# Three pairs of gathered rows in flight, another routing order, and a fourth buffer for an expert's first 128 result rows

## The chip, the cores and the metric

The kernel runs on the 8 cores of one Trainium2 chip, one batch row of the input on each core, with no exchange between the cores. The time is device microseconds of the slowest core, and a lower one is better. Each core has TensorE (PE in the rows), VectorE (DVE), ScalarE (ACT), GpSimd (POOL) and SyncE (SP), and 16 DMA engines. Two kinds of queue feed the DMA engines here: SP and ACT issue plain transfers, POOL issues those that cast and those that gather or scatter rows by an index.

## What is computed

One layer of a streaming encoder. The first half (sparse attention and pooling, merged through gates) is not touched by the change. The second half, for 2048 tokens of 1024 values per core, is a mixture of 32 experts of which each token uses two:

```python
h = h + merged @ w_out
u = rmsnorm(h, norm2_g)
g_logits = u @ w_gr + b_gr                 # 4 groups, the best one is taken
e_logits = u @ w_er + b_er                 # 8 experts per group, the best two are taken
top_v, top_i = top_k(e_logits[best group], 2)
gate = softmax(g_logits)[best group] * softmax(top_v)
y = sum over the token's two experts e of
        gate[e] * ((silu(u @ w_gate[e]) * (u @ w_up[e])) @ w_down[e])
out = rmsnorm(h + y, final_g)
```

## The kernel before

Five stages follow one another, and each engine has its own program for each: reading and projecting the input, attention, gates (line 1305 to 1337), routing, experts, and the last stage (line 1939 on). A core keeps 2048 tokens as 16 tiles of 128 rows.

**Conversion.** From the attention stage on, POOL also issues 96 transfers that read one third of an expert's weights each, cast it to bf16 and write it to a table in HBM (`convert`, line 950). Transfer number i waits until transfer i - `CONV_DEEP` has landed; `CONV_DEEP` is 8.

**Routing.** `pe_route`, `act_route`, `dve_route` and `pool_route` walk the 16 tiles in the order `WALK`; t is the step, u a tile that is some steps behind. For each tile TensorE multiplies the merged rows by w_out (16 matmuls, line 1668), VectorE adds the result to h (two adds, line 1571), ScalarE takes the sum of squares (line 1433), and VectorE the reciprocal of its root (line 1555). Then the row is scaled and multiplied by the second norm's vector `gbc[1]`. For tiles with an even t VectorE does that in one instruction (line 1562). For tiles with an odd t ScalarE scales into the one buffer `t32` (line 1427) and POOL multiplies (line 1419). ScalarE writes the normed rows to `u_rows` in HBM, TensorE transposes them (line 1676) and computes the 36 router logits (line 1684), and VectorE adds the bias into `lg_all` (line 1575).

The choice of experts is made for two halves of the tiles: the first half (g = 0) once the logits of 8 tiles are there, between the work on the later tiles, nine steps per t (`first_routing`), the second half (g = 1) after everything. A half has 30 small steps of VectorE (`dve_route_half`): steps 0 to 21 give `hot`, the experts of each token as ones; steps 22 to 25 give operands for the placing; steps 26 to 29 read the rank of each token within its expert. TensorE computes the ranks (`pe_ranks`): one matmul with a triangular matrix (line 1631), for the second half 8 more that add the totals of the first half (line 1634), and 7 that add the tiles ahead (line 1638). Then VectorE makes 16 selectors per half (`pick_rows`, line 1544) and TensorE places the rows with two matmuls for each (`pe_place`, lines 1648 and 1649). `routing_end` (16 steps, ('end', 0) to ('end', 15)) turns the placed numbers into `idx_g`, the rows to gather, and `idx_s`, the rows to scatter to. Each expert has room for 192 rows; steps 0 to 2 test whether one has more, and the result `flag` chooses a dense way for all cores that need it, which these inputs do not take.

**Experts.** They go in pairs. For pair i POOL issues three gathers (`pull`, line 1715): the first 128 rows of either expert, and a third one with 64 more rows for each. They land in `xg[i % 2]`, so two pairs are in flight. TensorE transposes the three (`pe_turn`, line 1766) while it works on the pair before. For each expert x it then does the gate and the up product, 16 matmuls each (`pe_gate_up`, line 1790), and the down product of the expert before, 8 matmuls in two parts (`pe_down`, line 1807). ScalarE and VectorE copy the results of an expert's first 128 rows to one of three buffers (`ysb[y % 3]`) and those of the other 64 to one of two, and POOL scatters them to `y_rows` in HBM (`push`, lines 1723 and 1730). POOL's order for even x is: pull the pair x/2 + 2, then push the expert x - 1. SP loads the weights of expert x + 4 (1.5 MB in two transfers) when TensorE is done with those of expert x (four buffers, lines 1380 and 1383). The weights of experts 0 to 2 are loaded during routing, those of expert 3 at its end. Nothing computes an order of the work here: each engine's program is written out, and semaphores join them.

## Time and profile before

| | us |
|---|---|
| median of 3 runs | 1257.82 |
| lowest and highest | 1255.53, 1258.66 |
| the profiled execution, its own time | 1254.57 |
| span of its slowest core (core 3) | 1253.0 |
| spans of the 8 cores | 1230.0 to 1253.0 |

| Stage on core 3 | from | to |
|---|---|---|
| reading and attention | 0 | 627 |
| gates | 627 | 798 |
| routing | 798 | 915 |
| experts | 915 | 1163 |
| last stage | 1163 | 1253 |

Busy shares of the span are TensorE 77%, VectorE 61%, ScalarE 53% and POOL 41%. The profile is of one execution, and all rows are of core 3, the slowest one. In the rows "us" is the time since the core's first instruction. A wait is given as idle time and the instruction or transfer that ended it. "issue" is time for which the profile shows nothing to wait for. The clock column (PEclk) is the granted clock of TensorE, where 1.00 is 2.4 GHz and 0.50 is 1.2 GHz.

### The profile page before, as it was taken

What the parts mean: (1) busy time and instruction counts of PE and PEld (TensorE: products, weight loads), DVE (VectorE), ACT (ScalarE), POOL (GpSimd) and SP (SyncE); (2) the same over time, 40 slices, a digit from 0 to 9 for tenths busy, and PEclk for the clock granted to TensorE, in tenths of its full rate; (3) what the DMA queues carried; (4) which work ended last, traced back from release to release, by engine and by line L of the source; (5) the groups of instructions that cost most, each with busy time, mean ns of one, the idle gap of its engine ahead of it and who ended that gap; (6) DMA issues with size and microseconds to landing.
All of it is one profiled execution on the core that took longest, in us unless ns stands there. A gap on an engine that the chain in (4) does not pass through costs nothing.

```text
span 1253.0 us, 22954 instructions; the slowest of 8 cores (1230.0 to 1253.0 us)
## 1 busy us (share of the span) xinstructions
PE 970.5 (77%) x7254; PEld 558.1 (45%) x7254; DVE 759.3 (61%) x1255; ACT 669.6 (53%) x1022; POOL 508.1 (41%) x925
## 2 busy tenths in 40 slices
PE   2789678699899999999799999897466887789000
PEld 1554342345454445556444444343255655566000
DVE  3557467889999999988333333356632323224695
ACT  5844666488989898878622222365223433333243
POOL 1118677666766656467411100022034334332132
PEclk9999876789999999999999999998669889889555
DMA  9602457657566666689996440262249899997894
GB/s 202 158 2 34 59 76 100 100 94 101 90 99 104 87 101 103 101 108 118 131 174 98 61 75 1 94 230 107 84 144 322 293 302 323 320 320 250 260 397 164
DMA packets 72141, 187.53 MB, mean 150 GB/s; under 512 B 16696, under 2 KB 28472, under 8 KB 65872
## 3 DMA queue, kind: packets, MB, share of 16 engines
q0 software_dynamic: 49136, 87.35, 41.5%
q1 hardware_dynamic: 18272, 86.05, 21.1%
q10 hardware_dynamic: 4608, 12.58, 2.5%
q8 instruction: 63, 1.03, 0.3%
q14 instruction: 62, 0.51, 0.2%
HBM read 222.93 MB, written 88.08 MB: 248 GB/s over the span
## 4 chain that ended last, share of the span: by engine, by line
PE 53%; issue 11%; DMA 11%; ACT 9%; DVE 8%; POOL 5%; another core or an unknown queue 1%; SPq 1%; ACTq 0%; POOLq 0%; DVEq 0%
PE ps L1316 9%; PE ps L1790 5%; DMA R<-u_rows,R 5%; PE ps L1102 5%; PE ps L1083 4%; PE ps L1085 4%; PE ps L1044 4%; ACT R L1133 3%; PE ps L1807 3%; DMA R<-y_rows 3%; PE ps L1668 3%; DMA R<-x 3%; PE ps L1305 2%; PE ps L1310 2%; PE ps L1029 2%
## 5 line engine op out<-in xcount | busy, mean ns | idle before, releaser
L1239 DVE TENSOR_SCALAR_CACHE_REDUCE R<-R 128x272 bf16<-128x272 f32 (+13 forms) x240 | 335.3, 1425 | 33.9 <-POOL R L992 31.1
L1172 ACT ACTIVATE R<-ps,R 128x1024 bf16<-128x1024 f32 x152 | 168.4, 1120 | 45.9 <-PE ps L1085 36.2
L1133 ACT ACTIVATE R<-ps 128x800 bf16<-128x800 f32 (+14 forms) x176 | 144.1, 845 | 29.1 <-PE ps L1029 19.4
L1904 DVE COPY R<-ps 128x512 f32<-128x512 f32 x64 | 44.2, 690 | 130.2 <-PE ps L1807 100.9
L1083 PE MATMUL ps<-R 128*128 128x512 bf16 x304 | 115.8, 381 | 1.2 <-DVE R L1250 0.4
L1316 PE MATMUL ps<-R 128*128 128x512 bf16 x512 | 116.1, 380 | 0.0
L1085 PE MATMUL ps<-R 128*128 128x512 bf16 x304 | 115.6, 380 | 0.0
L988 POOL TENSOR_SCALAR R<-R 128x1 f32<-128x1 f32 x240 | 77.3, 322 | 89.9 <-DVE R L1239 85.3
L1044 PE MATMUL ps<-R 128*128 128x400 bf16 (+14 forms) x352 | 97.8, 368 | 18.7 <-ACT R L1133 13.1
L1790 PE MATMUL ps<-R 128*128 128x192 bf16 x1024 | 104.6, 260 | 8.0 <-issue 7.2
L1335 DVE TENSOR_TENSOR R<-R,ps 128x512 f32<-128x512 f32 x64 | 43.9, 688 | 103.1 <-ACT R L1325 70.9
L1790 PEld LDWEIGHTS ps<-R 128*128 128x128 bf16 x1024 | 91.1, 103 | 31.8 <-issue 24.1
L992 POOL TENSOR_SCALAR R<-R 128x1 f32<-128x1 f32 x225 | 86.1, 383 | 39.6 <-POOL R L988 38.1
L1102 PE MATMUL ps<-R 128*128 128x129 bf16 x1216 | 92.7, 220 | 5.3 <-ACT R L1172 4.2
L1102 PEld LDWEIGHTS ps<-R 128*128 128x128 bf16 x1216 | 76.0, 98 | 30.2 <-issue 24.0
L1316 PEld LDWEIGHTS ps<-R 128*128 128x128 bf16 x512 | 50.3, 98 | 61.0 <-issue 1.0
L1807 PE MATMUL ps<-R 128*128 128x512 bf16 (+1 forms) x256 | 71.6, 404 | 7.5 <-ACT R L1869 6.7
L1723 POOL DMA_INDIRECT y_rows<-R x32 | 31.7, 992 | 112.2 <-DVE R L1904 51.7
L1029 PE MATMUL ps<-R 32*128 32x400 bf16 (+14 forms) x352 | 62.8, 369 | 6.8 <-ACT R L1133 3.8
L1325 ACT ACTIVATE R<-ps 128x512 f32<-128x512 f32 x32 | 19.1, 598 | 88.5 <-PE ps L1316 88.5
L1715 POOL DMA_INDIRECT R<-u_rows,R x48 | 49.4, 1028 | 39.5 <-DVE R L1621 24.8
L1869 ACT COPY R<-ps 128x512 f32<-128x512 f32 x64 | 37.4, 585 | 51.7 <-PE ps L1807 44.4
(205 smaller groups left out, 1764.3 us busy)
## 6 DMA issues: line engine op xcount, KB each, us to landing
R<-expert_bf SPq DMA_DIRECT2D x32, 1024.0 KB
R<-x SPq DMA_DIRECT2D x32, 512.0 KB, 5.9
expert_bf<-w_eg POOLq DMA_DIRECT2D x32, 512.0 KB, 6.4
expert_bf<-w_eu POOLq DMA_DIRECT2D x32, 512.0 KB, 6.6
expert_bf<-w_ed POOLq DMA_DIRECT2D x32, 512.0 KB, 6.6
R<-expert_bf SPq DMA_DIRECT2D x32, 512.0 KB
R<-y_rows SPq DMA_DIRECT2D x16, 1024.0 KB, 26.2
out<-R ACTq DMA_DIRECT2D x16, 512.0 KB, 8.7
```

The lines of the kernel that those rows point to most:

```text
L992: pool.tensor_scalar(out=mids[:, n:n + 1], in0=dds[:, n - 1:n], scalar1=Wc[:, n:n + 1], scalar2=mids[:, n - 1:n], op0=ALU.subtract, op1=AL ...
L1029: last = pe.matmul(wide[:, 512 * i:512 * i + c1 - c0], lhsT=iqT_all[32 * a_:32 * a_ + 32, g_, 128 * j:128 * (j + 1)], rhs=ikT[32 * a_:32 * ...
L1044: last = pe.matmul(banks[PSS][:, 0:c1 - c0], lhsT=diag2[p % 2][:, h, :], rhs=rbuf[ITEM_AT[(p, k)] % 2][:, i, 0:c1 - c0], start=(h == 0), s ...
L1083: pe.matmul(o, lhsT=cnT[:, kc0:kc0 + 128], rhs=qabs2[p % 2][:, 4 * q:4 * q + 4, :], start=True, stop=False)
L1085: last = pe.matmul(o, lhsT=mask, rhs=mk_ap(ident_bf, 0, [[pstep(ident_bf), 128], [0, 4], [1, 128]]), start=False, stop=True)
L1102: done = pe.matmul(acc[:, c0:c0 + 129], lhsT=pT[g // 2 % 2][:, h0:h0 + 128], rhs=ckeys[:, KEYS[p][ci], 0:129], start=False, stop=last and ...
L1133: act.activation(out=rbuf[at % 2][:, :, 0:c1 - c0], in_=v3(pairs[plan.place[('index', p, k)]][:, 0:1024], 512)[:, :, 0:c1 - c0], func=AF.R ...
L1172: act.activation(out=pT[n % 2], in_=pairs[plan.place[('logit', n)]][:, 0:1024], func=AF.Exp, scale=ATTN_SCALE, bias=negsh[:, p % 2:p % 2 + ...
L1239: dve.tensor_scalar(out=junk2[p % 2][:, 0:S], in0=score3[p % 3][:, 0:S], scalar1=mids[:, n - 1:n], scalar2=None, op0=ALU.is_ge, op1=ALU.ad ...
L1316: last = pe.matmul(banks[set_ + 2 + i][:, 0:512], lhsT=wt[:, kc, n4 * 128:(n4 + 1) * 128], rhs=uT[:, kc, c0:c0 + 512], start=(kc == 0), st ...
L1790: last = pe.matmul(banks[2 + 2 * (x_ % 2) + i][:, CAP * fh:CAP * (fh + 1)], lhsT=wbuf[x_ % 4][:, c_:c_ + 128], rhs=xTm[x_ % 4][:, kc, :], ...
L1807: last = pe.matmul(banks[6 + hh][lo:hi, 0:512], lhsT=hd[:, f, t0:t1_], rhs=wt[:, c_:c_ + 512], start=(f == 0), stop=(f == 1))
```

## The change

Four things are changed.

1. **Gathers.** `xg` gets a third set of three buffers, in memory that w_out and the squares held during routing. At the start POOL pulls pairs 0, 1 and 2, and for an even x it pulls the pair x/2 + 3. The first pull now waits also for the last w_out product and the last square, since it writes where their operands were. SP loads the weights of expert 3 only after the three gathers of pair 0 have landed.
2. **Routing.** Tiles 12 and 14 are now normed by ScalarE and POOL (as the odd ones), and tile 15 by VectorE. TensorE does the first half's ranks after the w_out product of the next tile, and not ahead of it. The 8 matmuls with the totals of the first half are issued after the first half's last placing, before the second half's logits are complete. In `routing_end` the three steps for the overflow test stand behind the one that gives `idx_g`, and the first pull waits for ('end', 7) where it waited for ('end', 10).
3. **Result buffers.** The first 128 rows of a result go to one of four buffers, and the fourth is `gbc[1]`.
4. **Conversion.** `CONV_DEEP` is 6. The semaphores that this frees are used by the new buffers.

The core of the diff; renamed waits at the end of the stage and in the dense way are left out:

```diff
+        xg.append([carve_at('R2', 28672, BF16, [P, D]), carve_at('R2', 30720, BF16, [P, D]), carve_at('R3', 32768, BF16, [P, D])])
...
-        ysb = [carve_at('R3', 12288 + 4096 * i, F32, [P, D]) for i in range(5)]
+        ysb = [carve_at('R3', 12288 + 4096 * i, F32, [P, D]) for i in range(5)] + [gbc[1]]
+        yfirst, yrest = [ysb[i] for i in (0, 1, 2, 5)], ysb[3:5]
...
-        CONV_DEEP = 8
+        CONV_DEEP = 6
...
+        X2_DVE = [0, 2, 4, 6, 8, 10, NT - 1]
+        X2_POOL = [t for t in range(NT) if t not in X2_DVE]
...
             w.wait_ge(s_ovf, 1)
+            for q in range(3):
+                w.wait_ge(d_xg[q], 16)
             load_gu_w(sp, 3)
             load_d_w(sp, 3)
...
-            if g == 1:
-                for j in range(NH, NT):
-                    pe.matmul(rkb, lhsT=ones_m, rhs=mk_ap(hot, 32 * j, [[pstep(hot), 128], [0, NH], [1, 32]]),
-                              start=False, stop=False)
...
+        def pe_first_totals(pe, w):
+
+            for j in range(NH, NT):
+                pe.matmul(banks[RKB][:, 0:256], lhsT=ones_m, rhs=mk_ap(hot, 32 * j, [[pstep(hot), 128], [0, NH], [1, 32]]),
+                          start=(j == NH), stop=False)
...
+                if t == NH + 6:
+                    pe_ranks(pe, w, 0)
+                elif t == NH + 7:
+                    for n in range(5):
+                        pe_place(pe, w, 0, n)
...
+                if t == NH + 7:
+                    for n in range(5, 14):
+                        pe_place(pe, w, 0, n)
+                elif t == NH + 8:
+                    for n in range(14, NT):
+                        pe_place(pe, w, 0, n)
+                    pe_first_totals(pe, w)
...
-                if i >= 2:
-                    w.wait_ge(s_turn, 3 * (i - 2) + q + 1)
-                pool.indirect_dma_start(out=xg[i % 2][q], out_offset=None, in_=urow_d,
+                if i >= 3:
+                    w.wait_ge(s_turn, 3 * (i - 3) + q + 1)
+                pool.indirect_dma_start(out=xg[i % 3][q], out_offset=None, in_=urow_d,
...
-                w.wait_ge(rv_t.sem, rv_t.at[('end', 10)])
+                w.wait_ge(rv_t.sem, rv_t.at[('end', 7)])
...
-                pull(pool, w, 0)
-                pull(pool, w, 1)
+                w.wait_ge(s_join, 2 * NT)
+                w.wait_ge(s_hsq, NT)
+                for i in range(3):
+                    pull(pool, w, i)
             for x_ in range(x0, x1):
-                if x_ % 2 == 0 and x_ // 2 + 2 < N_EXP // 2:
-                    pull(pool, w, x_ // 2 + 2)
+                if x_ % 2 == 0 and x_ // 2 + 3 < N_EXP // 2:
+                    pull(pool, w, x_ // 2 + 3)
```

How TensorE's instructions stand around the ranks of the first half. In these listings ps is the accumulation memory, R any of the arenas in SBUF, and the line numbers are those of the listing's own kernel. Before:

```order
L1684 MATMUL ps<-R 128x36 x7
L1631 MATMUL ps<-R 128x256 [waits s_route_set,s_routing]
L1638 MATMUL ps<-R 128x224
L1638 MATMUL ps<-R 128x192
L1638 MATMUL ps<-R 128x160
L1638 MATMUL ps<-R 128x128
L1638 MATMUL ps<-R 128x96
L1638 MATMUL ps<-R 128x64
L1638 MATMUL ps<-R 128x32
L1668 MATMUL ps<-R 128x512 [waits s_add]
```

In the changed kernel, where 1670 is the w_out product, 1683 the transposes, 1691 the logits, and 1638 and 1641 are the ranks:

```order
L1691 MATMUL ps<-R 128x36 x7
L1670 MATMUL ps<-R 128x512 [waits s_add]
L1670 MATMUL ps<-R 128x512 x7
L1670 MATMUL ps<-R 128x512 [waits s_add]
L1670 MATMUL ps<-R 128x512 x7
L1638 MATMUL ps<-R 128x256 [waits s_route_set,s_routing]
L1641 MATMUL ps<-R 128x224
```

The ranks have moved behind the next tile's w_out product.

TensorE at the end of routing, from the last logits to the ranks of the second half, before:

```order
L1684 MATMUL ps<-R 128x36 [waits s_logits]
L1684 MATMUL ps<-R 128x36 x7
L1684 MATMUL ps<-R 128x36 [waits s_ut2,s_logits]
L1684 MATMUL ps<-R 128x36 x7
L1631 MATMUL ps<-R 128x256 [waits s_routing]
L1634 MATMUL ps<-R 128x256 x8
L1638 MATMUL ps<-R 128x224
```

And in the changed kernel, from the last placing of the first half (1657, 1658) on, where 1648 is the matmuls with the first half's totals:

```order
L1657 MATMUL ps<-R 128x64 [waits s_pick]
L1658 MATMUL ps<-R 128x64
L1648 MATMUL ps<-R 128x256 x8
L1683 MATMUL ps<-R 128x128 [waits s_x2_even,s_ut2]
L1683 MATMUL ps<-R 128x128 x7
L1691 MATMUL ps<-R 128x36 [waits s_logits]
L1691 MATMUL ps<-R 128x36 x7
L1691 MATMUL ps<-R 128x36 [waits s_ut2,s_logits]
L1691 MATMUL ps<-R 128x36 x7
L1638 MATMUL ps<-R 128x256 [waits s_routing]
L1641 MATMUL ps<-R 128x224
```

The eight matmuls have moved from between the second half's wait and its ranks to ahead of the last tile's transposes.

POOL's queue at the start of the experts, before:

```order
L1715 DMA R<-u_rows,R 128x1024 [waits s_routing,s_flip2,d_u_row0,d_u_row1,d_u_row2,d_u_row3,d_u_row4,d_u_row5]
L1715 DMA R<-u_rows,R 128x1024 x5
L1715 DMA R<-u_rows,R 128x1024 [waits s_turn] x3
L1723 DMA y_rows<-R 4096x1024 [waits s_routing,s_y_act,s_y_dve]
L1715 DMA R<-u_rows,R 128x1024 [waits s_turn] x3
L1723 DMA y_rows<-R 4096x1024 [waits s_y_act,s_y_dve]
L1730 DMA y_rows<-R 4096x1024 [waits s_y_act,s_y_dve]
```

And in the changed kernel (1726 gathers, 1734 and 1741 scatter):

```order
L1726 DMA R<-u_rows,R 128x1024 [waits s_routing,s_flip2,d_u_row0,d_u_row1,d_u_row2,d_u_row3,d_u_row4,d_u_row5,s_join,s_h_square]
L1726 DMA R<-u_rows,R 128x1024 x8
L1726 DMA R<-u_rows,R 128x1024 [waits s_turn] x3
L1734 DMA y_rows<-R 4096x1024 [waits s_routing,s_y_act,s_y_dve]
L1726 DMA R<-u_rows,R 128x1024 [waits s_turn] x3
L1734 DMA y_rows<-R 4096x1024 [waits s_y_act,s_y_dve]
L1741 DMA y_rows<-R 4096x1024 [waits s_y_act,s_y_dve]
```

Nine gathers stand ahead of the first wait for a transpose where six stood; behind them gathers and scatters stand in the same pattern as before.

## Rows read from the trace of the kernel before

**Rows 1.** Spans and mean granted clock of the cores, the slowest one.
```profile
core 3: 1253.0 us, clock 0.891
```

**Rows 2.** What TensorE waited for, experts stage: line, total us, times, longest.
```profile
PE ps L1766 <- DMA R<-u_rows,R: 22.3, 10, 10.9
```

**Rows 3.** Stretches: from:to, length, TensorE busy (x), clock, DMA share, GB/s.
```profile
915.96:922.93 6.97, 0.00 (x0) 0.50 0.87 305
...
927.00:940.00 13.00, 12.94 (x123) 0.81 0.44 135
...
1058.00:1138.00 80.00, 62.75 (x550) 0.91 0.99 324
```

**Rows 4.** DMA queues, 915 to 1165 us: packets, MB, share of 16 engines.
```profile
q1 hardware_dynamic: 8499, 46.17, 57.2%
q0 software_dynamic: 10752, 25.19, 29.6%
```

**Rows 5.** Timeline of TensorE, transposes of three pairs: start, us, instruction, idle before.
```profile
1046.26 1.14 PE L1766 MATMUL ps<-R 128*128 128x128 bf16 x16
...
1059.66 0.66 PE L1766 MATMUL ps<-R 128*128 128x128 bf16 x8
...
1136.20 0.67 PE L1766 MATMUL ps<-R 128*128 128x128 bf16 x8 [0.91 <-DMA R<-u_rows,R]
```

**Rows 6.** Timeline of TensorE, second half of routing.
```profile
868.26 0.37 PE L1631 MATMUL ps<-R 128*128 128x256 bf16 x1 [5.82 <-DVE R L1470]
...
869.22 5.92 PE L1668 MATMUL ps<-R 128*128 128x512 bf16 x16
...
879.54 3.61 PE L1668 MATMUL ps<-R 128*128 128x512 bf16 x16
...
891.12 1.05 PE L1676 MATMUL ps<-R 128*128 128x128 bf16 x8
...
902.79 1.91 PE L1634 MATMUL ps<-R 128*128 128x256 bf16 x8
```

**Rows 7.** Timeline of VectorE, the same stretch.
```profile
858.55 2.65 DVE L1470 TENSOR_TENSOR R<-R 128x64 f32<-128x64 f32 x2
...
863.81 1.28 DVE L1562 SCALAR_TENSOR_TENSOR R<-R 128x1024 bf16<-128x1024 f32 x1 [0.24 <-DVE R L1555]
...
866.31 3.92 DVE L1470 TENSOR_TENSOR R<-R 128x64 f32<-128x64 f32 x8
...
872.90 0.69 DVE L1571 TENSOR_TENSOR R<-ps,R 128x512 f32<-128x512 f32 x1 [2.59 <-PE ps L1668]
...
883.26 0.69 DVE L1571 TENSOR_TENSOR R<-ps,R 128x512 f32<-128x512 f32 x1 [1.04 <-PE ps L1668]
```

**Rows 8.** Timeline of VectorE, the second half's choice begins, and reads its ranks.
```profile
894.38 0.19 DVE L1473 TENSOR_REDUCE R<-R 128x8 f32<-128x32 f32 x1
...
905.56 0.42 DVE L1470 TENSOR_TENSOR R<-R,ps 128x256 f32<-128x256 f32 x1 [0.96 <-PE ps L1638]
```

**Rows 9.** Timeline, a row is normed by ScalarE and POOL.
```profile
857.36 1.15 ACT L1427 ACTIVATE R<-R 128x1024 f32<-128x1024 f32 x1 [0.66 <-DVE R L1555]
...
858.77 2.35 POOL L1419 TENSOR_TENSOR R<-R 128x1024 bf16<-128x1024 f32 x1 [7.25 <-ACT R L1427]
```

**Rows 10.** Timeline of VectorE, the steps that give idx_g (1616) and idx_s (1621).
```profile
913.88 0.21 DVE L1616 TENSOR_TENSOR R<-R 128x48 int32<-128x48 f32 x1
...
915.25 0.19 DVE L1621 CAST R<-R 128x48 int32<-128x48 f32 x1 [0.25 <-DVE R L1619]
```

**Rows 11.** Timeline of POOL, the first gather is issued.
```profile
915.44 1.14 POOL L1715 DMA_INDIRECT R<-u_rows,R  x1 [24.84 <-DVE R L1621]
```

**Rows 12.** Timeline of TensorE, the first gather has landed.
```profile
922.93 1.04 PE L1766 MATMUL ps<-R 128*128 128x128 bf16 x8 [10.95 <-DMA R<-u_rows,R]
```

**Rows 13.** The conversions: ns min/median/max of an issue, first and last start, landing.
```profile
L956 POOL DMA_DIRECT2D expert_bf<-w_eg x32: 526/630/662, 133.0 to 723.5; - x32
...
DMA to landing us min/median/max: 4.9/6.6/27.8
```

89 lines of the change are left out of this document (40 added, 49 removed).

## The prediction

> **What bounds the kernel now.** The spans of the cores come first, since the slowest core sets the time: it is core 3 with 1253.0 us, at a mean granted clock of 0.891 [rows 1]. The profiled execution took 1254.57 us, 3.2 us less than the median of 1257.82. I make the sum as a difference against the span and put it on the median.
>
> The change touches routing and the experts, so I read those two stages and leave the rest alone. In the experts stage the list of TensorE's waits names the gathers: 22.3 us in 10 waits, of which 10.9 us is the first one, ahead of any expert, and 11.4 us comes later [rows 2]. That looks like a price for gathers that are too late. The windows say something else. From 1058 to 1138 us the 16 DMA engines are busy 99% of the time at 324 GB/s, while TensorE waits [rows 3]. A gather that comes late because the DMA engines are full is not helped by being asked for earlier; something else is late instead. The one stretch with room is the beginning: from 927 to 940 us the DMA share is 0.44 [rows 3].
>
> How far the DMA engines bound the stage follows from the bytes. SP's queue moved 46.17 MB, the weights of 29 experts, so 1.59 MB each. POOL's queue moved 25.19 MB for 16 pairs, so 1.57 MB per pair [rows 4]. A pair of experts therefore moves 2 x 1.59 + 1.57 = 4.75 MB, which takes 14.7 us at 324 GB/s. The transposes of the pairs begin at 1046.26, 1059.66 and, five pairs later, 1136.20 us [rows 5]. So TensorE can do a pair in 13.4 us (1046.26 to 1059.66), but the last five took 15.3 us each. With no gather wait the pace would fall to 14.7 us, where the DMA engines hold it, and not to 13.4.
>
> In routing the bound is a chain that goes back and forth between VectorE and TensorE. TensorE stands 5.82 us before the first half's ranks, and the w_out product behind them takes 5.92 us where the next one takes 3.61 us [rows 6]: after the stand its clock was lower. VectorE then waits 2.59 us for that product [rows 7].
>
> **The change, part by part.**
>
> Routing up to the second half's choice. Before, VectorE's reciprocal of tile 12 ends near 863.6 us. Then come the norm of tile 12 (1.28 us), the adds of tile 13, and eight steps of 3.92 us from 866.31 us, of which the fourth gives the ranks their input [rows 7]. In the changed kernel the norm goes to ScalarE and POOL, 1.15 us and 2.35 us [rows 9], so POOL multiplies from about 864.9 to 867.3 us. The trace shows what that does to VectorE: while POOL multiplied from 858.77 us, two small steps took 2.65 us [rows 7, 9], where eight of them take 3.92 us, about 0.5 us each. So POOL's product holds small VectorE steps for its whole length, and I let it do so here: the eight steps run from 867.3 to 871.2 us, 1.0 us later than before. TensorE meanwhile does the next w_out product inside its old 5.82 us wait, so it waits for the ranks about 3 us, and the product is ready when VectorE comes to its adds. They end near 872.7 us, where before the first of the two began at 872.90 and the second at 875.25. Then four rank steps and five selectors (3.2 us) lead to 876.0, and the adds of tile 15 end at 877.6. Before, the last one ended at 883.26 + 0.69 = 883.95 us [rows 7]. That is 6.3 us gained at this point.
>
> From the last add to the second half's first step the old kernel needs 894.38 - 883.95 = 10.4 us [rows 7, 8]. In the new one, POOL's product for tile 14 (about 877.5 to 879.9 us) holds the nine selectors, which then take 1.8 us to 881.7. The reciprocal and the norm of tile 15 on VectorE end at 883.4, two more selectors at 884.0. TensorE then places, does the eight totals (1.91 us [rows 6]) to 886.0, and only then transposes tile 15. From those transposes to the first step the old kernel takes 894.38 - 891.12 = 3.3 us [rows 6, 8]. So the second half begins at 889.3 us: -5.1 us, of which I take **-5**. If POOL's two products hold nothing, 4.4 us more is gained (-9.5). If TensorE's clock stays low through the next product too (5.92 against 3.61 us, 2.3 us), it is -2.7; I go to -2.
>
> Ranks of the second half. The eight totals leave the chain, and they took 1.91 us [rows 6]. But only 0.96 us of VectorE's time was a wait for these ranks [rows 8]; before that it had steps of its own to do. So the gain is **-0.9** and cannot be 1.9. The totals' new place is in the sum above.
>
> The first gather. idx_g is given at 914.09 us, and POOL issues at 915.44, the very time at which VectorE's last step before it ends (915.25 + 0.19) [rows 10, 11]. A step costs VectorE 0.34 us here (the one at 915.25 begins four steps and 1.37 us after that at 913.88). The three test steps stood ahead of the copies that wait for the placing, so moving them brings idx_g forward by 1.0 us if none of them lay beside that wait, and by nothing if all did. In that last case, and if POOL starts only when VectorE's row of steps is over, they delay the first gather by up to 1.0 us. I take **0**, with -1.0 and +1.0 as ends. The two new waits of the first pull are for work that ended long before.
>
> A rule of the Trainium skill bears on that coincidence. The page "SBUF — State Buffer", section "Who interferes with whom", says that VectorE and GpSimd share one pair of ports under an exclusive lock; by that rule POOL's issue would lose against VectorE's steps, and the end +1.0 would hold. The trace agrees with the rule for POOL's product (2.65 us for two steps) and leaves it open for the issue.
>
> From issue to the first transpose takes 922.93 - 915.44 = 7.5 us [rows 11, 12]. From 915.96 us on expert 3's weights are loaded beside them: until 922.93 us 305 GB/s x 6.97 us = 2.1 MB was moved [rows 3], of which three gathers of 0.17 MB (25.19 / 3 / 48) are 0.5 MB and the weights 1.6. The DMA engines were busy for 0.87 of that time, so they moved 0.35 MB/us, and the weights took 4.5 us of it. The change holds them back until the gathers have landed. Ends: 0 (the 7.5 us are the gather's own) and -4.5. I take **-3**, since nearly all that was moved before the first landing was weights. Expert 3 is needed some 20 us later, so its weights still come in time, in the stretch with a DMA share of 0.44.
>
> Here the skill speaks against the change. "DMA: Bandwidth & Descriptors", section "Queues, rings and completion order", says that a DMA engine takes turns between the queues it has work for, packet by packet. By that rule the weights could delay the gathers only by about their own size, and the gain would be under 1.5 us, a sum about 2 us smaller. The row with 2.1 MB before the first landing speaks against it.
>
> Three pairs in flight. Two effects. The third pair's gathers move 0.5 MB from the full stretch into the one with room: 0.52 / 0.324 = 1.6 us. And the last five pairs can go at 14.7 in place of 15.3 us: 3.0 us. Together **-4.5**. Ends: 0, if the weights become late by what the gathers no longer are, and -9.5, if the pace could really be 13.4 us (5 x 1.9).
>
> The fourth result buffer: what it could shorten is a wait of TensorE for a scatter to land, and its list has the gathers as the only transfers it stood for; **0**. Conversion six deep: 96 transfers are spread over some 600 us (those of one kind from 133.0 to 723.5 us), one in 6 us, so the sixth one back was issued some 37 us ago; a conversion lands after 6.6 us in the median and 27.8 at the longest [rows 13]: **0**.
>
> Sum: -5 - 0.9 - 3 - 4.5 = -13.4 us. The span would be 1239.6 us, and on the median 1257.8 - 13.4 = **1244.4 us**. The last stage keeps its length.
>
> **The rivals.**
>
> A, the gather waits are worth their full price: the DMA rate gives way, the pace is 13.4 us, and the stage gives -9.5. Sum -18.4, 1239.4 us; with POOL holding nothing in routing as well, -22.8, 1235.0 us. For it: 11.4 us of waits are in the list. Against it: 99% share at 324 GB/s.
>
> B, the transfers are as they are: the first gather takes its 7.5 us alone, and a wait for weights replaces the wait for gathers. Left are routing and some of the 1.6 us: -5 - 0.9 - 1 = -7, 1251 us. For it: the full DMA engines, and that no row shows a gather alone.
>
> C, routing gives nothing either, since POOL's two extra products hold VectorE and the clock stays low (-2), with B's stage: -3, 1255 us, no measurable change.
>
> D, slower: the gathers push the weights back until every expert of the late pairs starts with a stand for weights, and after a stand TensorE runs at the low clock: 16 matmuls of the w_out product took 5.92 in place of 3.61 us after one [rows 6]. If 2 us are lost so for each of 14 experts, that is +28, less the 13.4 of the sum: about 1272 us. It decides from 7 such experts on. Against it: the weights have a lead of four buffers, and TensorE's list shows no wait for them now.
>
> **How the numbers follow.** The forecast (-10 to -17 us, 1241 to 1248) has a chance of 0.50, A 0.19, B 0.20, C 0.07, D 0.04. Leaving out D, the outer part of C and the farthest of A, the range is 1235 to 1254 us. A measurement of this kernel tells 0.3% (3.8 us) from no change, so "faster" is below 1254.0: forecast, A, nearly all of B (0.87). Same is C and a rest of B (0.09), slower D (0.04).
>
> **What would show it.** In the changed profile the second half's first step should come 4 to 6 us earlier against the start of routing, the wait for its ranks should be 0.1 us, and the two small steps beside POOL's product for tile 12 should again be long. The first transpose of gathered rows should come about 4.5 us after the first issue. The gather waits behind it should be nearly gone, with the DMA share at 0.98 or more, at 320 to 330 GB/s, and pairs at 14.7 us. Pairs at 13.4 us are A; waits at the gate product (weights) in place of those at the transposes are B or, with long first matmuls, D. The forecast is wrong if the DMA rate moves with the number of gathers in flight, or if the cores that share the memory slow each other.

## The result, and the profile after

The changed kernel takes 1250.84 us (median). The ratio of its time to that of the kernel before, measured beside it, is **0.9937, 95% interval 0.9912 to 0.9961**. On 1257.8 us that is 7.9 us less (4.9 to 11.1), where 13.4 us less was forecast. In some executions of every kernel here one die is up to some 7% slower, most often at a lower granted clock, and the ratios and e7's single time leave these out. The profiled execution took 1249.62 us, and its slowest core is again core 3, answering to [rows 1]:

```profile
core 3: 1248.1 us, clock 0.899
```

Read first what the forecast read first. The routing of core 3, VectorE and GpSimd (POOL) in order of time (start, length, engine, line, instruction, idle before it), answering to [rows 7, 9]. The same product of POOL for tile 11 began at 858.77 us before and begins at 855.80 us now, so core 3 comes into this stretch 2.97 us earlier, in a part that the change leaves alone; that is taken off below.

```profile
855.80 2.35 POOL L1426 TENSOR_TENSOR R<-R 128x1024 bf16<-128x1024 f32 x1 [7.25 <-ACT R L1434]
862.16 2.35 POOL L1426 TENSOR_TENSOR R<-R 128x1024 bf16<-128x1024 f32 x1 [4.01 <-ACT R L1434]
```

```profile
861.89 6.08 DVE L1477 TENSOR_TENSOR R<-R 128x64 f32<-128x64 f32 x8
...
885.77 0.19 DVE L1480 TENSOR_REDUCE R<-R 128x8 f32<-128x32 f32 x1
...
896.16 0.42 DVE L1477 TENSOR_TENSOR R<-R,ps 128x256 f32<-128x256 f32 x1 [0.17 <-DVE R L1477]
...
904.21 0.21 DVE L1620 TENSOR_TENSOR R<-R 128x48 int32<-128x48 f32 x1
```

The eight small steps took 3.92 us before [rows 7] and take 6.08 us now, with POOL's new product for tile 12 (862.16 us, 2.35 us) among them: 2.16 us more, nearly the product's length. The same shows in the next stretch, where POOL multiplies for tile 14 (874.47 us, 2.34 us): five selectors before it take 1.50 us, and the first two beside it 2.59.

```profile
871.33 1.50 DVE L1551 TENSOR_SCALAR R<-R 128x256 bf16<-128x256 bf16 x5
...
874.31 2.59 DVE L1551 TENSOR_SCALAR R<-R 128x256 bf16<-128x256 bf16 x2
```

Not every step of VectorE is held. Between these two, POOL multiplies for tile 13, and the steps that read the ranks run beside that product in 0.42 us each, as they do with no product beside them [rows 8]:

```profile
869.60 2.36 POOL L1426 TENSOR_TENSOR R<-R 128x1024 bf16<-128x1024 f32 x1 [5.09 <-ACT R L1434]
```

```profile
869.76 0.42 DVE L1480 TENSOR_REDUCE R<-R 128x8 f32<-128x256 f32 x1
870.28 0.42 DVE L1477 TENSOR_TENSOR R<-R,ps 128x256 f32<-128x256 f32 x1
```

The second half's choice begins at 885.77 us against 894.38 [rows 8], 8.61 us earlier and 5.6 us after the 2.97 are off. Ahead of its first step on the second ranks VectorE is idle for 0.17 us, and that behind its own last step, where it waited 0.96 us for the ranks before [rows 8].

Then the first gather, on POOL and TensorE of core 3, answering to [rows 11, 12]:

```profile
905.89 1.14 POOL L1726 DMA_INDIRECT R<-u_rows,R  x1 [29.08 <-DVE R L1625]
```

```profile
910.44 1.05 PE L1779 MATMUL ps<-R 128*128 128x128 bf16 x8 [4.79 <-DMA R<-u_rows,R]
...
915.64 2.72 PE L1803 MATMUL ps<-R 128*128 128x192 bf16 x16 [1.28 <-issue]
```

4.55 us pass from issue to the first transpose, where it was 7.5. Up to here the forecast's path holds: 9.5 us are gained on core 3 at the first transpose, without the 2.97. But the gain at the end is 7.9. What became of the rest is in the experts. TensorE's waits there, core 3 (line, what it waited for: us in total, times, longest), against [rows 2]:

```profile
PE ps L1820 <- ACT R L1882: 23.4, 15, 7.1
PE ps L1779 <- ACT R L1859: 15.6, 10, 2.4
```

and the stretch of [rows 3] from 1058 us (length, then busy time of TensorE, weight loads, VectorE, ScalarE, POOL; granted clock, DMA share, GB/s):

```profile
1058.00:1138.00 80.00, 62.60 (x550) 47.30 (x549) 24.17 (x42) 25.51 (x43) 25.67 (x26) 0.89 0.96 313
```

The gather waits are gone but for the first landings, as forecast. In their place TensorE waits 23.4 us at the down product (L1820) for ScalarE's copies of results (L1882), 6.7 us before. (The second row, 15.6 us, is transposes that wait for ScalarE's copy of the one before; it was 11.0 us.) TensorE was busy 62.75 us of these 80 before [rows 3], and is busy 62.60 us now: in this stretch deeper gathers changed the name of the wait and nothing else. The DMA share of 0.96 and the 313 GB/s lie below the 0.98 and the 320 to 330 GB/s that were to be expected. Over the whole of the full stretch, 960 to 1140 us, core 3 moved 314 GB/s before and moves 314 now:

```profile
960.00:1140.00 180.00, 143.47 (x1235) 106.36 (x1236) 55.26 (x102) 64.97 (x101) 69.77 (x69) 0.91 0.96 314
```

```profile
960.00:1140.00 180.00, 139.65 (x1256) 104.76 (x1254) 56.63 (x106) 64.29 (x102) 67.18 (x67) 0.92 0.97 314
```

On core 4, ScalarE in order of time shows what its copy waits for:

```profile
1073.16 0.58 ACT L1882 COPY R<-ps 64x512 f32<-64x512 f32 x1 [7.46 <-DMA y_rows<-R]
...
1087.56 0.58 ACT L1882 COPY R<-ps 64x512 f32<-64x512 f32 x1 [5.68 <-DMA y_rows<-R]
...
1105.05 0.58 ACT L1882 COPY R<-ps 64x512 f32<-64x512 f32 x1 [10.40 <-DMA y_rows<-R]
```

It is the 64-row result, which has two buffers, and whose earlier scatter has not landed.

### The profile page after: what moved, and what is told of

Same layout as the page of the kernel before. It is cut to its first block, busy times and chain, and to the rows that moved or that the text cites. A ratio compares the mean times of both kernels' runs of the same rounds, so it can differ in the third digit from the quotient of the medians.

```text
span 1248.1 us, 22958 instructions; the slowest of 8 cores (1221.0 to 1248.1 us)
## 1 busy us (share of the span) xinstructions
PE 957.6 (77%) x7254; PEld 553.7 (44%) x7254; DVE 759.8 (61%) x1254; ACT 668.8 (54%) x1023; POOL 512.6 (41%) x926
## 4 chain that ended last, share of the span: by engine, by line
PE 50%; DMA 13%; issue 11%; ACT 10%; DVE 8%; POOL 5%; another core or an unknown queue 2%; ACTq 0%; POOLq 0%; DVEq 0%; SPq 0%
PE ps L1318 9%; PE ps L1803 5%; PE ps L1104 4%; DMA R<-y_rows 4%; DMA y_rows<-R 4%; PE ps L1085 4%; PE ps L1087 4%; PE ps L1046 4%; PE ps L1820 3%; ACT R L1135 3%; DMA R<-w_bp 2%; PE ps L1307 2%; PE ps L826 2%; PE ps L1312 2%; PE ps L1031 2%
## 5 line engine op out<-in xcount | busy, mean ns | idle before, releaser
L1241 DVE TENSOR_SCALAR_CACHE_REDUCE R<-R 128x272 bf16<-128x272 f32 (+13 forms) x240 | 335.1, 1425 | 33.0 <-POOL R L994 30.3
L1803 PE MATMUL ps<-R 128*128 128x192 bf16 x1024 | 103.8, 257 | 11.7 <-issue 11.7
L1046 PE MATMUL ps<-R 128*128 128x400 bf16 (+14 forms) x352 | 93.8, 355 | 19.8 <-ACT R L1135 14.1
L1803 PEld LDWEIGHTS ps<-R 128*128 128x128 bf16 x1024 | 89.9, 102 | 34.7 <-issue 27.4
L1820 PE MATMUL ps<-R 128*128 128x512 bf16 (+1 forms) x256 | 70.2, 398 | 24.7 <-ACT R L1882 23.4
L1882 ACT COPY R<-ps 128x512 f32<-128x512 f32 x64 | 37.5, 586 | 74.6 <-PE ps L1820 41.1
L1726 POOL DMA_INDIRECT R<-u_rows,R x48 | 49.3, 1027 | 42.2 <-DVE R L1625 29.1
## 6 DMA issues: line engine op xcount, KB each, us to landing
out<-R ACTq DMA_DIRECT2D x16, 512.0 KB, 11.1
```

The lines of the kernel that those rows point to most:

```text
L1046: last = pe.matmul(banks[PSS][:, 0:c1 - c0], lhsT=diag2[p % 2][:, h, :], rhs=rbuf[ITEM_AT[(p, k)] % 2][:, i, 0:c1 - c0], start=(h == 0), s ...
L1241: dve.tensor_scalar(out=junk2[p % 2][:, 0:S], in0=score3[p % 3][:, 0:S], scalar1=mids[:, n - 1:n], scalar2=None, op0=ALU.is_ge, op1=ALU.ad ...
L1803: last = pe.matmul(banks[2 + 2 * (x_ % 2) + i][:, CAP * fh:CAP * (fh + 1)], lhsT=wbuf[x_ % 4][:, c_:c_ + 128], rhs=xTm[x_ % 4][:, kc, :], ...
L1820: last = pe.matmul(banks[6 + hh][lo:hi, 0:512], lhsT=hd[:, f, t0:t1_], rhs=wt[:, c_:c_ + 512], start=(f == 0), stop=(f == 1))
```

## A way of reading that the experiments need

The time is that of the slowest of eight cores, and one execution's cores differ by 20 us and more. So for each profile three things were taken from all eight cores: when the first gather is issued, how long it is from there to the first gate product (L1803), and the stage from the first gate product to the last down product (L1820). For the stage one thing has to be looked at first. The list of waits of core 3 in the changed kernel has these rows:

```profile
DVE R L1917 <- remote: 34.4, 8, 5.0
...
ACT R L1859 <- remote: 17.5, 8, 2.9
```

"Remote" is an idle time ended by nothing that the core's own records show. On cores 0 to 3 of that execution such waits come to 46 to 62 us between 900 and 1160 us, on cores 4 to 7 to 0.0. In every profile of this study the waits lie on the four cores of one die and (but for 1.4 us on one core) none on the other: in the profiles of before, the changed kernel and e1 to e8 on cores 0 to 3, in those of e9 to e12, which ran on one chip, on cores 4 to 7. e1 and e10, which are one kernel, have them on different dies, so it isn't the kernel that chooses the die, and stages are compared on the four cores without it. The price is that the slowest core, which sets the time, is mostly one of the other four.

| kernel | ratio to before, 95% | first gather issued, 8 cores | to first gate product | stage, 4 cores | TensorE waits for gathers / for result copies |
|---|---|---|---|---|---|
| before | 1 | 910.9 | 11.1 | 224.9 | 27.2 / 1.8 |
| changed | 0.9937 (0.9912 to 0.9961) | 905.4 | 9.6 | 225.8 | 0 / 30.9 |
| e5, changed again | 0.9942 (0.9918 to 0.9966) | 903.8 | 8.7 | 223.4 | 0 / 29.0 |
| e1, two pairs | 0.9900 (0.9859 to 0.9942) | 903.5 | 8.8 | 225.8 | 29.1 / 1.4 |
| e10, e1 again | 0.9959 (0.9929 to 0.9988) | 904.5 | 8.8 | 222.9 | 25.5 / 2.0 |
| e2, three pairs alone | 0.9967 (0.9935 to 0.9998) | 910.4 | 11.4 | 223.3 | 0 / 30.7 |
| e3, three rest buffers | 0.9944 (0.9911 to 0.9977) | 903.5 | 9.4 | 224.6 | 0 / 29.8 |
| e4, weights not held | 0.9925 (0.9893 to 0.9957) | 902.6 | 12.1 | 221.9 | 0 / 29.2 |
| e6, routing only | 0.9961 (0.9924 to 0.9998) | 902.4 | 12.0 | 224.5 | 28.2 / 1.5 |
| e7, no down weights | 1226.3 us, one execution | 902.8 | 9.0 | 192.7 | 0 / 7.5 |
| e8, spread | 0.9896 (0.9879 to 0.9914) | 903.0 | 9.3 | 223.1 | 29.7 / 1.6 |
| e11, e8 again | 0.9909 (0.9873 to 0.9945) | 905.6 | 8.8 | 224.6 | 30.3 / 1.5 |
| e9, old routing | 1.0015 (0.9982 to 1.0049) | 911.0 | 9.3 | 221.0 | 0 / 26.8 |
| e12, spread, all deep | 0.9916 (0.9884 to 0.9947) | 903.5 | 9.8 | 223.6 | 29.3 / 1.4 |

Times in us, medians over the cores of one profile each; the waits are those after 925 us, in the medians of the same four cores. Cores 0 and 1 of e3's profile, and 6 and 7 of e10's, have remote waits of 142 to 222 us; none of them is among the four cores of a stage, and in the other two columns they move a median by little. One kernel, profiled twice, differs by up to 2.9 us in the stage (e1 and e10), so differences of that size between kernels say nothing. In every profile TensorE also stands once, for 3 to 10 us between experts 5 and 6, where each engine reads `flag` and branches; no wait names it and it is in no column (6.1 us before and 7.0 in the changed kernel, medians over the cores).

On the other four cores, those with remote waits, the median stage was 224.2 us before, 234.6 and 228.1 us in the two profiles of the changed kernel, 223.3 us in e4, and 226 to 229 us in e1, e2, e6, e8, e9, e11 and e12. Whether the changed forms lose some 3 us there, with before profiled once, isn't shown. The last stage kept its length: from the last down product to the end it takes 93.9 us before and 94.1 us in the changed kernel, medians over the cores.

## The experiments

Four theories are told apart. Theory 1: the third pair earned nothing net, because the wait went over to the result buffers, of which there are too few. Theory 2: the forecast's sum, 4.5 us for the third pair and 3 us for the held-back weights. Theory 3: the DMA engines set the pace of the experts' stage, whichever buffer TensorE is seen waiting for, so that only an earlier start or fewer bytes move its end. Theory 4: the remote waits come from gathers issued back to back.

**The third pair undone (e1, and e10 once more).**

```
-                if i >= 3:
-                    w.wait_ge(s_turn, 3 * (i - 3) + q + 1)
-                pool.indirect_dma_start(out=xg[i % 3][q], out_offset=None, in_=urow_d,
+                if i >= 2:
+                    w.wait_ge(s_turn, 3 * (i - 2) + q + 1)
+                pool.indirect_dma_start(out=xg[i % 2][q], out_offset=None, in_=urow_d,
...
-                for i in range(3):
+                for i in range(2):
                     pull(pool, w, i)
...
-                if x_ % 2 == 0 and x_ // 2 + 3 < N_EXP // 2:
-                    pull(pool, w, x_ // 2 + 3)
+                if x_ % 2 == 0 and x_ // 2 + 2 < N_EXP // 2:
+                    pull(pool, w, x_ // 2 + 2)
```

> The changed kernel with gathers two pairs deep again (six buffers for gathered rows, the third pair asked for at expert 0); the new routing order, the held-back weights of expert 3 and the fourth result buffer stay. Theory 1 (the third pair earned nothing net: what it saved in gather waits came back as waits for the result rows and as a stand in expert 0): within 2 us of the changed kernel, so about 1249 to 1253 us, 0.993 of the kernel before; TensorE waits at L1779 for gathered rows again (5 us or more after the first pair), and its waits at the down product for L1882 shrink from 23 us to under 10. Theory 2 (the forecast's: three pairs are worth 4.5 us): 1255 us, 0.997.

> Two pairs deep in the changed kernel once more, now beside the other forms: 0.990 in its first comparison. Theory 3: the depth is worth nothing, so 0.9935 plus or minus 0.0025 as the changed kernel; if the third pair does harm, 0.989 to 0.991 again.

0.9900 and 0.9959, with intervals that overlap by less than 0.002; between them lies 0.993, against 0.9937 and 0.9942 for three pairs. So in this kernel the third pair is worth nothing that can be measured, and e1 alone would have misled: it looked like 4 us of harm. The waits moved as theory 1 had it: TensorE waits 25 to 29 us for gathers again and 1 to 2 us for result copies.

**The third pair alone (e2).** In the kernel before:

```
+        xg.append([carve_at('R2', 28672, BF16, [P, D]), carve_at('R2', 30720, BF16, [P, D]), carve_at('R3', 32768, BF16, [P, D])])
...
-        CONV_DEEP = 8
+        CONV_DEEP = 6
...
                 pull(pool, w, 1)
+                pull(pool, w, 2)
             for x_ in range(x0, x1):
-                if x_ % 2 == 0 and x_ // 2 + 2 < N_EXP // 2:
-                    pull(pool, w, x_ // 2 + 2)
+                if x_ % 2 == 0 and x_ // 2 + 3 < N_EXP // 2:
+                    pull(pool, w, x_ // 2 + 3)
```

> The kernel before with the three pairs of gather buffers alone (and the six conversion buffers whose semaphores they take); old routing order, expert 3's weights not held back, three result buffers. Theory 1: within 2 us of the kernel before, 1.000 plus or minus 0.0015. Theory 2 (the forecast's): 4.5 us faster, 0.9964. Both: the nine first gathers lie beside the weights of expert 3, so the first transpose comes 7.5 us or more behind the first gather's issue.

0.9967, so 4.1 us faster with an interval from 0.3 to 8.2 us, outside the band of theory 1 and on the forecast's number. Alone it speaks for theory 2, and e9 below, which has the third pair and more, speaks against it; the two intervals meet at a gain of 0.3 to 2.3 us. The profile shows no clear source for a gain: gather issued at 910.4, gate product 11.4 us later, stage 223.3, all within 2 us of before. The first transpose comes 7.1 us behind the issue, 6.9 before.

**A third buffer for the 64-row results (e3).** The sixth 4 KB buffer goes to these, and the first 128 rows have three again:

```
-   yfirst, yrest = [ysb[i] for i in (0, 1, 2, 5)], ysb[3:5]
+   yfirst, yrest = [ysb[i] for i in (0, 1, 2)], [ysb[i] for i in (3, 4, 5)]
```

> The changed kernel with the sixth 4 KB result buffer given to the 64-row results (three of them) and three for the first 128 rows. Theory 1 (late pairs stand because the two buffers for 64-row results wait for their scatters, 22 to 25 us each): TensorE's 23.4 us in 15 waits at the down product for ACT L1882 fall under 8 us, L1882's waits for the scatter of 10.8, 7.9 and 7.6 us are gone, and the time falls by 3 to 6 us to 1245 to 1248 us, 0.989 to 0.991 of the kernel before. Rival (the transfers as a whole are the bound in the late pairs): the wait moves to L1779's gathers or L1803's weights and the time stays at 1250 plus or minus 1.5.

The waits of ScalarE for 64-row scatters are gone, and others stand there. Core 5 of this kernel, ScalarE in order of time:

```profile
1061.85 0.59 ACT L1882 COPY R<-ps 128x512 f32<-128x512 f32 x1 [6.29 <-DMA y_rows<-R]
...
1092.38 0.59 ACT L1882 COPY R<-ps 128x512 f32<-128x512 f32 x1 [7.97 <-DMA y_rows<-R]
```

Now it is the 128-row result that waits for its scatter. TensorE's wait is 29.8 us, not under 8, and the ratio is that of the changed kernel. Theory 1 as it was written falls: a third buffer for these results doesn't change the pace. The time is the rival's, though the wait went neither to the gathers nor to the weights, where the rival had it. Its reading is that the transfers as a whole set the pace and TensorE is seen waiting for whichever of them comes last; e7 tests that.

**Expert 3's weights not held back (e4).**

```
-   for q in range(3):
-       w.wait_ge(d_xg[q], 16)
    load_gu_w(sp, 3)
```

> The changed kernel without the wait that holds expert 3's weights back until the first three gathers have landed. If the held-back weights made the first gather faster (4.55 us from issue to first transpose, 7.49 before): the first transpose comes 7 to 7.5 us behind the issue again. What that is worth at the end: by the forecast 3 us (1253); by theory 1, in which the early lead is partly given back in expert 0, 0 to 2 us (1250 to 1252).

The expectation on the first transpose missed. It still comes 4.1 us after the issue (median of eight cores; 4.0 in the changed kernel, 6.9 before). In this kernel the routing's new end alone does this: SP's weights wait for the last step of routing, which lies behind idx_g by more than before, so that on core 3 the load is issued at 907.36 us, 1.5 us or so after the first gather, and not 0.5 us after it as before. (With the old end it is the held-back weights that do it: 3.9 us in e9, which holds them, and 7.1 in e2, which doesn't.) It is the second and third gathers that pay: the gate product comes 12.1 us behind the issue, not 8.7 to 9.6. So holding the weights back is worth 2.5 to 3.4 us, at the gate product. At the end it is worth nothing that shows: 0.9925 against 0.9937 and 0.9942.

**The changed kernel again (e5).**

> The changed kernel once more, beside the kernels of this call, so that they are compared with it on one chip: 0.9937 of the kernel before, plus or minus 0.0025. Medians over the eight cores, as in its first profile: first gather issued 5 to 7 us earlier than in the kernel before; from the first gate product to the last down product 229 to 235 us by theory 1 (longer than the 225 us of the kernel before), 222 to 226 us if the first profile's 232 us was a chance of that execution.

0.9942, after 0.9937. Over all eight cores the stage is 223.7 us, not the 232.3 of the first profile; on the four cores without remote waits 223.4 and 225.8. So the 232.3 us was mostly a matter of that execution, and of its die with the remote waits.

**Routing alone (e6)** is e1 and e4 in one.

> The changed kernel with gathers two pairs deep and expert 3's weights not held back: what stays is the routing order and the fourth result buffer. Theory 3 (the 16 DMA engines, 0.91 to 1.00 busy from 960 to 1140 us in both kernels, set the pace from expert 4 on, so that only the start of the experts and not the depth of the gathers moves their end): 0.990 to 0.993 of the kernel before, the routing's 5 to 7 us less what the slower first gather costs, and 222 to 227 us from the first gate product to the last down product. Theory 2 (the forecast's: the third pair 4.5 us, the held weights 3 us): 7.5 us slower than the changed kernel, 0.9997.

0.9961 (0.9924 to 0.9998), 4.9 us faster than before. That lies between theory 3's 0.990 to 0.993 and theory 2's 0.9997, and the interval reaches both, so the time decides nothing. The stage is 224.5 us, theory 3's number, and the gate product late as in e4.

**A third of the weight bytes left out (e7).**

```
-   if x_ > 0 and x_ + 3 < N_EXP:
-       w.wait_ge(s_prj, 4 * x_)
-       load_d_w(sp, x_ + 3)
```

The waits for these loads are left out as well.

> The changed kernel without the loads of the down weights of experts 4 to 31, a third of the weight bytes (their products run on what the buffers hold, so the output is another). Theory 3 (transfers set the pace): the experts' stage (median over the cores from the first gate product to the last down product) falls from 232 us by 12 to 20 us, to the pace of TensorE at the full clock, about 13.3 us per pair, and TensorE's waits for scatters fall away with it. Theory 1 in its narrow form (buffer counts alone set the pace): it stays within 4 us of 232.

This is the one kernel that changes the stage: 192.7 us on the four cores (30 us less), 197.8 over all eight (34 us below the changed kernel's first 232.3, 26 below e5's 223.7). It is more than was expected of either theory, and in the direction of theory 3. The one execution took 1226.3 us, 27 us less than the kernel before beside it (1253.2). Core 4 of before, of the changed kernel and of e7, the stretch from 960 to 1060 us:

```profile
960.00:1060.00 100.00, 82.48 (x724) 63.16 (x737) 33.66 (x64) 40.05 (x62) 42.60 (x42) 0.91 0.99 324
```

```profile
960.00:1060.00 100.00, 81.41 (x712) 62.65 (x724) 33.57 (x64) 37.04 (x61) 42.48 (x42) 0.90 1.00 317
```

```profile
960.00:1060.00 100.00, 91.78 (x878) 71.61 (x894) 40.11 (x76) 45.89 (x73) 52.66 (x52) 0.98 0.95 311
```

Before and after, the DMA engines are 0.99 and 1.00 busy; TensorE runs 724 and 712 matmuls in 100 us. Without the down weights it does 878, at a granted clock of 0.98, which is close to its full 2.4 GHz, and the DMA engines are still 0.95 busy. TensorE's waits on core 4 say the same, in the kernel before, the changed one, e8 and e7 in turn:

```profile
PE ps L1766 <- DMA R<-u_rows,R: 22.8, 13, 3.8
```

```profile
PE ps L1820 <- DVE R L1917: 28.9, 7, 7.0
```

```profile
PE ps L1784 <- DMA R<-u_rows,R: 30.6, 9, 5.6
```

```profile
PE ps L1817 <- DVE R L1914: 5.4, 2, 3.9
```

**The gathers issued one at a time between the scatters (e8, and e11 once more).**

```
 for x_ in range(x0, x1):
-    if x_ % 2 == 0 and x_ // 2 + 3 < N_EXP // 2:
-        pull(pool, w, x_ // 2 + 3)
-    if x_ > 0:
+    if x_ % 2 == 1:
+        pull(pool, w, x_ // 2 + 3, (0,))
         push(pool, w, x_ - 1)
+        pull(pool, w, x_ // 2 + 3, (1,))
+    elif x_ > 0:
+        pull(pool, w, x_ // 2 + 2, (2,))
+        push(pool, w, x_ - 1)
```

> The changed kernel with each pair's three gathers issued one at a time between the scatters, from expert 1 on, so that nine and not twelve stand in a row at the start and never three in a row later. Theory 4 (while GpSimd issues gathers back to back, TensorE's signals reach ScalarE, VectorE and SyncE late, about 1.1 us behind the third issue): the idle times that end by remote at L1859, L1846, L1904 and L1917 fall from some 52 us (34.4 and 17.5 in two rows) under 20 us, and TensorE's stands in expert 0 are gone, which brings the weights of expert 4 about 2.5 us earlier. At the end 2 to 3 us faster than the changed kernel if the early start counts, else the same. Rival (those idle times have another cause, such as the transfers of the gathers themselves): they stay as they are.

> The gathers issued singly between the scatters once more: 0.9896 in its first comparison. Theory 3 with the depth worth nothing: 0.993 or so, as the changed kernel. If the order on GpSimd's queue earns something of its own: 0.988 to 0.991 again.

Theory 4's first expectation missed: the remote waits don't go, they only stand at another line, here on core 3 of e8:

```profile
ACT R L1878 <- remote: 33.6, 9, 4.1
```

With the 10.6 and 6.8 us in two other rows they come to 51 us, as in the changed kernel. Its second one came: from the first gate product to SP's issue of expert 4's weights the four cores with remote waits need 5.8 to 6.2 us in e8, against 7.2 to 9.6 and 7.5 to 9.6 us in the two profiles of the changed kernel. The time is another matter: 0.9896 and 0.9909, both at the upper end of what any form reached. e8 and the changed kernel (e5) ran on one chip, side by side, and their intervals (0.9879 to 0.9914, 0.9918 to 0.9966) don't meet. This is the version to take: 11 to 13 us faster than before. The stage on the quiet cores doesn't tell why (223.1 against 223.4 us). On the four cores with remote waits the longest stage is 227.9 us in e8 and 228.0 in e11, against 231.6 and 236.3 us in the two profiles of the changed kernel, and it is there that the slowest core mostly lies. That fits, and so does the earlier issue of expert 4's weights, but e2's four have 226.7 with three gathers in a row, and e12 below, with the gathers spread, has 246.5 us on one of its four. The cause stays open.

**The old routing under everything else (e9).** The changed kernel with before's alternate products on POOL, totals and last steps.

```
-                    if u in X2_DVE:
+                    if u % 2 == 0:
...
-            for i, t in enumerate(X2_POOL):
-                w.wait_ge(s_t32, i + 1)
+            for t in range(1, NT, 2):
+                w.wait_ge(s_t32, t // 2 + 1)
...
-                if t == NH + 6:
-                    pe_ranks(pe, w, 0)
...
+                if t >= NH + 3:
+                    pe_first_routing(pe, w, 9 * (t - NH - 3), 9 * (t - NH - 2))
...
-                w.wait_ge(rv_t.sem, rv_t.at[('end', 7)])
+                w.wait_ge(rv_t.sem, rv_t.at[('end', 10)])
```

> The changed kernel with the whole routing order of the kernel before (alternate vector products on GpSimd to the end, first totals behind the ranks, the overflow's steps ahead of the index's); three pairs, fourth result buffer and held-back weights of expert 3 stay. Theory 3 (the routing's lead is what the change earns, the buffers earn nothing net): 0.998 to 1.001 of the kernel before; medians over the cores: first gather issued at 909 to 912 us, as before, and first gate product 8.5 to 10 us behind it, against 11.1 before. The forecast's sum, with routing at 5.9 us: 7.5 us faster than before, 0.994.

1.0015 (0.9982 to 1.0049): all the buffers and the held weights together, with the old routing, earn nothing that shows; a gain of 7.5 us lies outside the interval, and so does 2.4. Its gather is issued at 911.0 us, as before, and its gate product comes 9.3 us behind it. So without the routing order nothing is left of the change's gain. What the order gives by itself is less sharply known (e6: 0.3 to 9.6 us).

The profile of e9 doesn't fit neatly. On its quiet cores the stage is 221.0 us, the shortest of all kernels that move every byte, so that by the sums of the table its last down product comes 5.6 us earlier than before. The time shows nothing of it; the slowest core of that profile, core 7, is on the other die, with a stage of 236.6 us.

**Every buffer deep (e12):** e8's order, and `yfirst` four with `yrest` three.

> The spread gathers, and a third buffer for the 64-row results beside the four for the first 128 rows (seven result buffers). Theory 3 (transfers set the pace, whichever buffer TensorE is seen waiting for): the median stage from first gate product to last down product stays at 222 to 227 us, the time that of the spread kernel within 2 us, and the waits at the down product, where they vanish, come back at gathers or weights. Theory 1 (result buffers are the bound): the stage falls by 3 us or more, and the ratio by 0.003.

0.9916, 0.9 us slower than e11 beside it, stage 223.6 us: theory 3's case. 29.3 us of waits stand at the gathers, 1.4 at the result copies. With seven result buffers and nine for gathered rows TensorE stands as long as with five and six.

## Why the prediction was right, and where it missed

The sign was right, and 1250.8 us lies in the range (1235 to 1254); the number was 6.4 us too low. The time is the one of rival B, which the range took in. Of the 13.4 us, 7.5 were put on two terms that gave nothing that shows at the end, and the routing brought the first gather forward by somewhat more than its 5.9. That the time came out within the range is in part luck. By steps:

- **Routing to the second half's choice, -5:** -5.6 on core 3. POOL's product did hold VectorE's small steps and its selectors for its length; the reading of two small steps beside such a product was the right one. (The steps that read the ranks weren't held; the prediction didn't need them to be.) POOL's product for tile 14 also held the nine selectors, as taken. The low clock that was feared is there (the w_out product behind the ranks takes 5.30 us, and the granted clock is 0.72 from 867 to 873 us), but VectorE never waits for it. The page "SBUF — State Buffer" of the Trainium skill ("Who interferes with whom", one lock for the ports that VectorE and GpSimd share) agrees with both rows.
- **Ranks, -0.9:** -0.8. **idx_g, 0:** on core 3 idx_g comes 9.67 us earlier (913.88 to 904.21) and the issue 9.55 us (915.44 to 905.89), with 8.61 and 0.8 of it explained above, so the term is -0.1 to -0.3. The first pull now starts while VectorE still has two steps to do (905.94 and 906.26 us), so the +1.0 didn't come, and these two run at their usual length inside the 1.14 us of the issue. That POOL's issue before began just as a step of VectorE ended was chance. It begins 1.35 us behind the end of idx_g before and 1.47 us now.
- All routing terms were -5.9. Over the cores, the first gather is issued at 910.4 to 911.0 us in the three profiles with the old order and at 902.4 to 905.6 us, 903.5 in the middle, in the eleven with the new one: **-7.4 us**. Why that is 1.5 us more than on core 3 isn't known. e2 and e9 have the old order and the conversion six deep, and issue at 910.4 and 911.0 us: the conversion cost nothing there, as forecast.
- **The first gather, -3:** 7.5 to 4.55 us on core 3, 6.9 to 4.0 in the medians. The size held, and the reason holds for the kernel before: with the old routing order the held weights make the first gather faster (7.1 us in e2, 3.9 in e9). In the changed kernel the new end of routing does that already (e4), and the held weights speed up the other two gathers (9.6 and 8.7 us to the gate product, not 12.1). But it was put down as a gain at the end, and by e9 and by e4 beside the changed kernel it isn't one that shows. Weights that are held back are still to be moved, in a stage that the DMA engines fill. The Trainium skill's rule of turns between the queues ("DMA: Bandwidth & Descriptors", "Queues, rings and completion order") would have made it under 1.5 us; 2.9 us were measured at the first landing, so the rows were the better guide for the size.
- **Three pairs in flight, -4.5: this is the step that failed.** It gave nothing that shows (e1 and e10 together 0.993, the changed kernel 0.9937 and 0.9942; stage 225.8 and 223.4 us against 224.9), and by e9 no more than 2.3 us; only e2, read alone, gives 4.1 us. The waits for gathers, 27 us in sum after the first ones, became 30 us of waits for scatters of results, on every quiet core. The rows had it: [rows 3] has the DMA engines 0.99 busy, and the prediction wrote itself that a gather which is late for that reason isn't helped by being asked for earlier. Then it took five late pairs at 15.3 us against a 14.7 us worked out from bytes, and booked the difference. But the 14.7 us came from the 324 GB/s of one stretch. Over 960 to 1140 us core 3 moved 314 GB/s before and after, and a pair's 4.75 MB take 15.1 us at that. The pairs do come at that pace in the mean: 15.0 us from 1001.38 to 1136.20 us before, and 15.1 us from 1009.30 to 1130.27 us now. The one pair in 13.4 us and the five at 15.3 were a split of the same transfers over pairs, not room: after the change core 3 starts its pairs, by their first transposes, 13.6, 13.5 and 13.5 us apart from 1009 to 1050 us, and then 14.0, 16.4, 16.3, 13.4 and 20.3 us apart to 1130 us. That the late ones lack what the early ones took ahead fits this, and isn't shown by itself. The 1.6 us for bytes moved to the start were of a kind that could be real, and are below what shows.
- **Fourth result buffer, 0:** no run has it alone, and e9, which has it, gains nothing; the reason was wrong. "The list has the gathers as the only transfers it stood for" is a statement on the kernel before; with the gathers out of the way the result buffers were next.
- **Rivals.** B had the time (1251 us), with the right idea that another wait takes the gathers' place, and the wrong one: the profile puts no wait of TensorE down to weights on any core, but to copies of results that wait for scatters. Its other half missed, the first gather doesn't keep its 7.5 us. A's premise, that the DMA rate gives way, isn't borne out: 317 GB/s against 324 in the stretch of core 4 above. C's routing at -2 is excluded by the -5.6. D's stands for weights didn't come; TensorE's waits for gathers and results are 30.9 us where they were 29.0.

The sum as it should have been: -7.4 for routing up to the first gather, and 0 for all that only changes when a transfer is asked for: 1250.4 us. It is made from what was measured, so that it meets 1250.8 proves little; e6, which has the routing order without the third pair and the held weights, gave 4.9 us.

## What to carry to other kernels

Here, with the DMA engines 0.93 to 0.99 busy from 960 to 1140 us, deeper buffers renamed the wait and didn't shorten it. In such a stage count the bytes, take their rate over the whole stage and not from its best stretch, and don't believe a gain read off a wait unless it removes bytes or fills a stretch in which the engines have room. Test that early with a kernel that leaves bytes out: e7 changed the stage by 30 us, where the times of the other forms, with intervals of 0.2 to 0.4% to either side, were hard to tell apart. And with eight cores, look at which cores carry waits that their own records can't explain before reading one core's stage as the kernel's, and repeat a measurement that surprises or pleases: e1 came back 0.006 higher.

## What was not expected of the hardware

- **One die of the two has waits of its own.** On it ScalarE, VectorE and SP are released late, in time with POOL's gathers, though what they wait for was done before. POOL, ScalarE and VectorE of core 3 in the kernel before:

```profile
941.34 1.01 POOL L1715 DMA_INDIRECT R<-u_rows,R  x1 [0.27 <-issue]
...
943.45 1.01 ACT L1846 COPY R<-ps 128x1024 bf16<-128x1024 bf16 x1 [0.53 <-remote]
943.55 0.69 DVE L1904 COPY R<-ps 128x512 f32<-128x512 f32 x1 [4.68 <-remote]
```

  TensorE's products that VectorE waits for had ended at 941.34 us; VectorE moves at 943.55, 1.2 us behind the end of the third issue in a row. In the changed kernel twelve gathers are issued in a row at the start, and TensorE of core 3 then creeps through expert 0:

```profile
921.26 0.33 PE L1803 MATMUL ps<-R 128*128 128x192 bf16 x2 [1.16 <-issue]
922.13 0.24 PE L1803 MATMUL ps<-R 128*128 128x192 bf16 x1 [0.54 <-issue]
923.00 0.24 PE L1803 MATMUL ps<-R 128*128 128x192 bf16 x1 [0.63 <-issue]
```

  From its first gate product to SP's issue of expert 4's weights core 3 needs 8.8 us (915.64 to 924.43), core 4 of the same execution 5.5 (913.95 to 919.45); before, with nine gathers in a row, it was 6.1 and 5.5, and in e8, again with nine, 5.9 and 5.4. That the issues on GpSimd are the cause isn't shown: issued singly (e8), they left the waits as large in sum, and e2 issues twelve in a row and has 5.9 to 6.1 us on its four cores. What they cost shows where transfers don't hide it: in e7 the stage takes 186 to 195 us on the four quiet cores and 201 to 217 on the other four.
- **A gather needs about 4 us from issue to use** when no weights are queued with it (3.7 to 4.5 us on most cores; 4.7 to 5.8 on the others), and the first of them keeps that even with 1.5 MB of weights issued 1.5 us behind it (4.1 us in e4 and e6). With the weights 0.5 us behind it, it takes 6.9 us (7.1 in e2).
